# Order of the keys' phase and of its transfers, and which engine makes the weights' low parts in attention

**Profile.** One profiled execution on the slowest core, in us unless ns is written; L12 is line 12 of the kernel. 1 busy time (PEld: TensorE's weight loads), 2 busy tenths in 40 slices (PEclk: granted clock), 3 DMA queues, 4 the chain that ended last, 5 costly groups with the idle time before them and its releaser, 6 DMA issues. The chain is left out here.

```text
span 1097.9 us, 11476 instructions; the slowest of 8 cores (1079.0 to 1097.9 us)
## 1 busy us (share of the span) xinstructions
PE 826.2 (75%) x4118; PEld 591.9 (54%) x4118; DVE 661.2 (60%) x1368; ACT 268.6 (24%) x569; POOL 253.6 (23%) x228
## 2 busy tenths in 40 slices
PE   2899979999999979999999869965354544344454
PEld 2686867778888768888887548941011110011111
DVE  6955456536532126666666746775858686776556
ACT  4486445522312112222222301120101011010000
POOL 1000022213322300000000001743343342534210
PEclk9899989999999969999999989997776676666678
DMA  9817644537234155455445898999999999999994
GB/s 290 286 39 255 184 117 103 155 104 242 77 116 127 46 192 184 175 174 178 173 181 193 277 339 296 331 307 341 342 344 332 337 342 335 338 341 335 337 348 187
DMA packets 56584, 258.04 MB, mean 235 GB/s; under 512 B 14768, under 2 KB 19152, under 8 KB 27728
## 3 DMA queue, kind: packets, MB, share of 16 engines
q0 software_dynamic: 18432, 134.23, 35.7%
q1 hardware_dynamic: 29072, 112.45, 30.7%
q10 hardware_dynamic: 9024, 10.64, 3.9%
HBM read 247.31 MB, written 9.98 MB: 234 GB/s over the span
## 5 line engine op out<-in xcount | busy, mean ns | idle before, releaser
L378 PE MATMUL bank<-act_hi,w_hi 128*128 128x512 f32 x384 | 159.9, 416 | 11.0 <-DVE w_lo L363 10.1
L2347 PE MATMUL bank<-w_raw,mixes 128*64 128x512 f32 x144 | 90.5, 771 | 97.6 <-ACT mixes L2392 71.8
L378 PE MATMUL bank<-act_lo,w_hi 128*128 128x512 f32 x384 | 158.0, 411 | 0.0
L378 PE MATMUL bank<-act_hi,w_lo 128*128 128x512 f32 x384 | 158.0, 411 | 0.0
L2347 PE MATMUL bank<-act_hi_raw,mixes 128*64 128x512 f32 x112 | 77.3, 834 | 96.4 <-ACT mixes L2392 69.0
L404 PEld LDWEIGHTS bank<-act_own,w_raw 128*128 128x128 f32 x768 | 109.0, 198 | 18.0 <-ACT pre_q L1864 6.5
L404 PE MATMUL bank<-act_own,w_raw 128*128 128x64 f32 (+1 forms) x768 | 108.1, 274 | 9.2 <-ACT pre_q L1864 6.3
L2347 PEld LDWEIGHTS bank<-w_raw,mixes 128*64 128x64 f32 x144 | 22.9, 173 | 163.5 <-issue 82.0
L2347 PEld LDWEIGHTS bank<-act_hi_raw,mixes 128*64 128x64 f32 x112 | 19.0, 186 | 150.0 <-ACT mixes L2392 75.8
L378 PEld LDWEIGHTS bank<-act_hi,w_hi 128*128 128x128 f32 x384 | 73.9, 192 | 25.4 <-issue 7.3
L378 PEld LDWEIGHTS bank<-act_hi,w_lo 128*128 128x128 f32 x384 | 73.6, 192 | 13.8 <-issue 1.2
(11 more groups left out here) (372 smaller groups left out, 1549.9 us busy)
## 6 DMA issues: line engine op xcount, KB each, us to landing
w_raw<-in_w_values SPq DMA_DIRECT2D x24, 1024.0 KB, 7.2
w_raw<-in_w_att SPq DMA_DIRECT2D x16, 1024.0 KB, 11.2
w_raw<-in_w_mem_kv SPq DMA_DIRECT2D x8, 1024.0 KB, 12.0
w_raw<-in_w_keys SPq DMA_DIRECT2D x8, 1024.0 KB, 10.2
w_raw<-in_w_mix SPq DMA_DIRECT2D x8, 1024.0 KB, 4.8
w_raw<-in_w_out SPq DMA_DIRECT2D x6, 1024.0 KB, 6.9
w_raw<-in_peer_wq SPq DMA_DIRECT2D x6, 1024.0 KB, 30.6
act_lo_raw<-in_peer_wq SPq DMA_DIRECT2D x4, 1024.0 KB, 23.2
```

Source lines behind the costliest of these rows:

```text
L378: mm = pe.matmul(out, w, x, start=(m == 0), stop=(m == SPLIT_MM - 1))
L2347: mm = pe.matmul(bank[0:OWN, 4 + d, :], mixes[:, e % RING, :], cols(V_PLACES[e % V_SLOTS][0], d), start=False, stop=(e == STEPS - 1))
```

**Starting point.**

| what | value |
|---|---|
| time, median of 3 runs | 1109.15 us (1106.36 to 1113.46) |
| profiled execution, its own time | 1099.8 us |
| its span, slowest core (core 0) | 1097.9 us |
| spans of the 8 cores | 1079.0 to 1097.9 us |
| PE busy in the span | 826.2 us (75%) |
| DVE busy | 661.2 us (60%) |
| ACT, POOL busy | 268.6 and 253.6 us |
| DMA busy, by the page's slices | high at the start, 1 to 6 tenths to the middle, 8 or 9 tenths in the last 18 of 40 slices |

**Computes.**

```python
a_mat = lower + jnp.eye(C, dtype=f32)      # per head and chunk, unit lower triangular
u = lax.linalg.triangular_solve(a_mat, v_beta, left_side=True, lower=True, unit_diagonal=True)
w = lax.linalg.triangular_solve(a_mat, k_beta * jnp.exp(g)[..., None], left_side=True, lower=True, unit_diagonal=True)
...
z = jnp.einsum('bhqd,bhkd->bhqk', qb, kb).astype(jnp.float32) * scale
a = jnp.where(causal, jnp.exp(jax.nn.log_sigmoid(z) + after), 0.0)
```

**Modification.** In the keys' phase DVE makes the four pieces before `lows`, and head 1's `lows` goes behind the columns of head 2; the products of odd heads have a second bank; the zero fill and its tile go. `keep_low` becomes a method, and the last head's store is issued by SP at the start of the attention. The inverses' tensor holds only the diagonal blocks, stored with one transfer. The inverses are loaded as four transfers into a tile that POOL has cleared. SP loads the first head's keys at the values' start and waits for them before it goes on with weights; ACT copies first. DVE runs the first value convolution before it turns the inverse; POOL clears a part of `h1`. In attention `split_lo` moves from POOL to DVE. The last three units of query weights are issued in the next phase.

```diff
 # delta_keys: SP
-            zeros = decay[:, 1, :].unsqueeze(1).to_broadcast([P, GH, T])
-            sp.dma_start(dram["inverses"].rearrange("h p t -> p h t"), zeros).then_inc(core.s_zeroed, 16)
...
-                if h == 2:
-                    keep_low(0)
-                if h > 1:
-                    keep_low(h - 1)
+                for g in {2: (0, 1)}.get(h, (h - 1,) if h > 2 else ()):
+                    sp.wait_ge(s_low, g + 1)
+                    core.keep_low(sp, g)
...
-            keep_low(GH - 1)
 # delta_keys: PE, products
-                if h:
-                    pe.wait_ge(s_low, h)
+                if h > 1:
+                    pe.wait_ge(s_low, h - 1)
...
-                    mm = pe.matmul(chunk(KK_PS, n), chunk(y[:, h % 2, :], n), chunk(k_beta_t, n), start=True, stop=True)
+                    mm = pe.matmul(chunk(kk(h), n), chunk(y[:, h % 2, :], n), chunk(k_beta_t, n), start=True, stop=True)
 # delta_keys: DVE, for h in range(2, GH)
                 if h == 2:
                     lows(0)
-                lows(h - 1)
+                if more:
+                    lower(2)
+                if h > 2:
+                    lows(h - 1)
                 norms(h)
-                if more:
-                    lower(1)
                 columns(h)
-                if more:
-                    lower(1)
+                if h == 2:
+                    lows(h - 1)
 # attention: SP
+            core.keep_low(sp, GH - 1)
             sp.dma_start(norm_w[:, :], dram["att_norm_w"]).then_inc(s_params, 16)
...
-            for h in range(GH):
-                if h in (2, 4, 6):
-                    core.load_unit(sp, VAL0 + 1 + h // 2)
-                for b in range(SQUARES):
-                    sp.dma_start(block_source(dram["inverses"], h, b), block_rows(h, b)).then_inc(s_kept_inverses, 16)
-            core.load_unit(sp, VAL0 + RAW - 1)
+            sp.dma_start(dram["inverses"].rearrange("h b n k i -> (h b n) (k i)"), squares.rearrange("p k i -> p (k i)")).then_inc(s_kept_inverses, 16)
+            for c in range(VAL0 + 2, VAL0 + RAW):
+                core.load_unit(sp, c)
 # attention: DVE (the same two lines go from POOL's list)
                 dve.tensor_scalar(prob[:, :], prob[:, :], inv_sum[:, :], None, ALU.mult).then_inc(s_prob, 1)
+                core.split_lo(dve, unit(s + 1, U_SK) if s + 1 < SH else VAL0)
...
                 invert_blocks(10 * s + 1, min(10 * s + 11, SQUARE - 1))
+                core.split_lo(dve, unit(s + 1, U_SV) if s + 1 < SH else VAL0 + 3)
 # delta_values: load_keys
-            for tile, name in ((inv_t[:, h % 2, :], "inverses"), (low_t[:, :], "lows"), (keys_in[:, h % 2, :], "keys")):
+            eng.wait_ge(s_clear, max(h, 1))
+            for b in range(SQUARES):
+                rows = slice(b * SQUARE, (b + 1) * SQUARE)
+                eng.dma_start(blocks(inv_t[:, h % 2, :])[rows, :, rows], dram["inverses"][h, b].rearrange("n k i -> k n i")).then_inc(s_keys_in[h % 2], 16)
+            for tile, name in ((low_t[:, :], "lows"), (keys_in[:, h % 2, :], "keys")):
                 eng.dma_start(tile, dram[name][h]).then_inc(s_keys_in[h % 2], 16)
 # delta_values: SP
+            load_keys(sp, 0)
+            wait_keys(sp, 0)
             for c in range(VAL0 + RAW, Q0 + 2):
                 core.load_unit(sp, c)
...
-            for c in range(Q0 + 2, UNITS - 1):
+            for c in range(Q0 + 2, UNITS - 3):
 # delta_values: ACT
-            load_keys(act, 0)
-            load_ends(act, 0)
-            act.preload_act_table_set("exp_and_others")
             take(0, V)
             take(0, Q)
+            act.preload_act_table_set("exp_and_others")
+            load_ends(act, 0)
             tanh(0, V)
+            take(0, Z)
             tanh(0, Q)
             square(0)
-            take(0, Z)
 # delta_values: DVE
-            dve.memset(core.h1[OWN:P, :], 0.0).then_inc(s_zero, 1)
+            dve.wait_ge(s_zero, 1)
+            conv(0, V, range(TAPS))
             turn_inverse(0)
-            dve.wait_ge(s_zero, 2)
+            conv(0, Q, range(TAPS))
             dve.wait_ge(s_masks, 3)
-            conv(0, V, range(TAPS))
-            conv(0, Q, range(TAPS))
+            dve.wait_ge(s_rest_zero, 1)
 # delta_values: POOL
+            pool.memset(inv_t[:, :, :], 0.0).then_inc(s_clear, 1)
...
+            pool.wait_ge(s_masks, 3)
+            pool.memset(core.h1[OWN:P, :], 0.0).then_inc(s_rest_zero, 1)
...
+                if h and h + 1 < GH:
+                    pool.wait_ge(s_rstd, h)
+                    pool.memset(inv_t[:, (h + 1) % 2, :], 0.0).then_inc(s_clear, 1)
+                    pool.wait_ge(s_clear, h + 1)
 # mix_out: SP
-            core.load_unit(sp, UNITS - 1)
+            for c in range(UNITS - 3, UNITS):
+                core.load_unit(sp, c)
```

More of the change, by code:

```diff
@@ L265, in open_delta, with keep_low @@
         self.decay_le, self.exp_run = sb("decay_le", [P, GH, OWN]), sb("exp_run", [P, GH, OWN])
-        self.s_lows, self.s_zeroed = ctx.enter_context(self.nc.semaphore("lows_stored")), ctx.enter_context(self.nc.semaphore("inverses_zeroed"))
+        self.s_lows = ctx.enter_context(self.nc.semaphore("lows_stored"))
     def open_low(self, ctx):
         self.low = ctx.enter_context(self.nc.sbuf_tensor("low", [P, T], F32))
+    def keep_low(self, eng, h):
+        eng.dma_start(self.dram["lows"][h], self.low[:, :]).then_inc(self.s_lows, 16)
+        for b in range(SQUARES):
+            rows = slice(b * SQUARE, (b + 1) * SQUARE)
+            eng.dma_start(self.dram["diagonals"][h, b].rearrange("n k i -> k n i"), blocks(self.low[:, :])[rows, :, rows]).then_inc(self.s_lows, 16)
     def gate_weights(self):
@@ L815, in chunk, with kk @@
             return tile[:, n * P:(n + 1) * P]
+        def kk(h):
+            return bank[:, 4 + h % 2, :]
         def kind(k):
@@ L841, in _ @@
             core.load_unit(sp, KEY0 + RAW + 1)
-            sp.wait_ge(s_zero_tile, 1)
-            zeros = decay[:, 1, :].unsqueeze(1).to_broadcast([P, GH, T])
-            sp.dma_start(dram["inverses"].rearrange("h p t -> p h t"), zeros).then_inc(core.s_zeroed, 16)
-            def keep_low(h):
-                sp.wait_ge(s_low, h + 1)
-                sp.dma_start(dram["lows"][h], core.low[:, :]).then_inc(core.s_lows, 16)
-                for b in range(SQUARES):
-                    rows, cols = slice(b * SQUARE, (b + 1) * SQUARE), slice(b * SQUARE, (b + 1) * SQUARE)
-                    sp.dma_start(dram["diagonals"][h, b].rearrange("n k i -> k n i"), blocks(core.low[:, :])[rows, :, cols]).then_inc(core.s_lows, 16)
             for h in range(GH):
@@ L1135, in lows @@
                 for n in range(TB):
-                    ins = dve.scalar_tensor_tensor(out=chunk(core.low, n), in0=chunk(KK_PS, n), scalar=core.key_scale[:, h, n:n + 1],
+                    ins = dve.scalar_tensor_tensor(out=chunk(core.low, n), in0=chunk(kk(h), n), scalar=core.key_scale[:, h, n:n + 1],
                                                    in1=chunk(decay[:, h % 2, :], n), op0=ALU.mult, op1=ALU.mult)
@@ L1289, in unit @@
             return ATT0 + 4 * s + u
-        def block_rows(h, b):
-            first = TB * (SQUARES * h + b)
-            return squares[first:first + TB, :, :]
-        def block_source(table, h, b):
-            rows = table[h][b * SQUARE:(b + 1) * SQUARE, :].rearrange("k (n i) -> n k i", n=TB)
-            return rows[:, :, b * SQUARE:(b + 1) * SQUARE]
         own = core.act_own[:, :, PAD:PAD + OWN]
@@ L2645 @@
     dram["run_rows"] = nc.dram_tensor("run_rows", (TB * GH, P), F32).ap()
-    dram["diagonals"] = nc.dram_tensor("delta_diagonals", (GH, SQUARES, TB, SQUARE, SQUARE), F32).ap()
-    for name in ("keys", "key_ends", "lows", "inverses"):
+    for name in ("diagonals", "inverses"):
+        dram[name] = nc.dram_tensor("delta_" + name, (GH, SQUARES, TB, SQUARE, SQUARE), F32).ap()
+    for name in ("keys", "key_ends", "lows"):
         dram[name] = nc.dram_tensor("delta_" + name, (GH, P, T), F32).ap()
```

17 lines of the change are left out of this document (6 added, 11 removed).

**Predicted.** TensorE was taken as full in attention and head loop, DMA engines in the experts' stage, leaving seams and keys' stage. Terms summed to 31.7 us, off the median 1109.15: 1077.5, written 1078; range 1072 to 1094.

**Effect.** Faster: a run takes 3.3% less time than it did.

The changed kernel takes 1074.18 us (median of four runs) beside 1108.91 of the kernel before (1106.36 to 1113.46): 34.7 us faster, where 31.7 were forecast. The ratios leave out a run that a lower clock of some cores made clearly longer, here one of 1090.02 us with 0.863 on cores 6 and 7. The three others are 1071.62 to 1076.40, with a median of 1071.97; the ratio is 0.967, with a 95% interval of 0.958 to 0.976. Measured again in a later session, the two stood at 1075.03 (median of three runs) and 1097.61: ratio 0.979 (0.974 to 0.985), 22.6 us.

The account below looks back on a forecast made before the run.

Parts of the forecast that it names:

- Keys' stage (11.9 + 2.0): Keys' stage: TensorE's waits for low parts (10.1 us) and products' tile (1.8) go, plus 2.0 us of clock.
- Keys to attention (1.7 + 1.5): Phase's end before attention: moving head 7's store cuts TensorE's pause from 2.6 to 0.91 us; clock gives 1.5 more.
- Attention (0): Attention: moving eight low parts from GpSimd to VectorE costs nothing, as TensorE is full there.
- Attention to values (11.1): Start of the values' stage: the queries' square sums come at 394.5 instead of 405.6 us, 11.1 us sooner.
- The lower bound of 4.4: Start of the values' stage: only 4.4 us won if TensorE's own work stays slow, 16.7 us from 384.4.
- Loop over the heads (-1.0): Loop over the value heads: six transfers instead of three and GpSimd memsets lose 1 us, bounds 0 to 4.9.
- Values to the output block (2.8 + 1.7): Start of the output block: moving query weights cuts TensorE's 3.71 us pause by 2.8 us; clock gives 1.7 more.
- The rival of the tail: Before the gathers: query weights' transfers, not the scores, set the gathers, so 4.5 us go; 1082 us, chance 0.08.
- The pieces do meet GpSimd's mask: Rival, keys' stage: moved pieces slowed beside GpSimd's masking, four waits return, 5.4 us; 1083 us, chance 0.12.
- The keys don't land late: Rival, values' start: keys still land late through small pieces or the boundary transfer, 6.7 us less; 1084 us, chance 0.10.
- VectorE is no bound in the attention: Rival, attention: VectorE becomes the bound, all 18.3 us on the path, gain only 13.4; 1096 us, chance 0.08.
- nor ScalarE's issue one in the loop: Rival, head loop: ScalarE's four more transfers per head cost up to 38 us over seven heads; 1115 us, chance 0.07.

Follow-up runs that it names:

- the order alone: Kernel before with only the keys' stage reordered: low pieces right behind the silu, two product banks, head 1's low tile behind the columns; 1084.87 us, ratio 0.990.
- the bank for Z: Changed kernel with the first head's Z projection in a free bank, Q's convolution and silu ahead of the inverse's turn; 1072.19 to 1087.85 us, called unusable.
- head 1's low tile later: Changed kernel with head 1's low tile made behind head 3's convolution and decays instead of ahead of them; 1076.14 to 1088.82 us.
- the last experiment: Changed kernel with two halves for the keys' low tile and a free bank for the first head's Z projection; 1071.45 to 1075.05 us, ratio 0.975.

**Why the prediction was right, and where it wasn't.**

**Keys' stage (11.9 + 2.0).** The waits named are gone, and the removal is shown by the order alone. The step that failed is "TensorE's own stream, which then has no wait left": the tile of head 1, put behind the columns, takes its wait for the store from the pieces and lays it on the next convolution, 1.0 to 1.9 us on seven cores. On core 0 that was hidden by its longest wait before, 4.7 us, where five cores have 2.5 to 3.5; so 15.7 were measured with the phase's end on core 0, and 13.4 in the mean. That mean is a high one: over seven profiles with this stage as changed it is 10.9 to 13.4. The order alone and the phase's end give 8.2 and 1.6 of it. The zero store, put at 0, goes in the changed kernel only, and no run goes without it alone, so whether the rest is its doing or chance isn't shown.

**Keys to attention (1.7 + 1.5).** Right: the pause is 0.97, and undoing the step brings it back on every core, with the clock's part on six of eight.

**Attention (0).** Right: undone, it changes nothing.

**Attention to values (11.1).** The order of events was right, and the turn of the inverse comes 7.2 us after the attention's last matmul on core 0, sooner than the 9.4 forecast. The step that failed is TensorE's own work "at the full clock": behind the pause of 1.72 us the clock falls on all eight cores, in an experiment behind one of 0.98 on five, and that work, not the chain behind the keys, ends last. It took 12.0 us from the restart where about 8.6 were taken; at the full clock it takes 7.4 (cores 3 to 5 with the bank for Z). From the attention's end to the square sums it is 13.7 on core 0, not 12.0; and the other cores started from less, 21.9 to 24.5 before on six of them, so their mean is 7.0. The lower bound of 4.4 was mis-sized too. The 16.7 us that it took for this work hold a wait of TensorE for ScalarE's copy of Z, which stood behind the keys and which the change moves forward:

```profile
401.45 0.70 PE L404 MATMUL bank<-act_own,w_raw 128*128 128x67 f32 x2 [2.85 <-ACT pre_z L1864]
```

So 9.4 us were won on core 0 though the work stayed slow. The choice of the upper value "since the weights now wait" isn't borne out: without that wait the turn comes 0.2 us later.

**Loop over the heads (-1.0).** Mis-sized: the price is 0, up to ten transfers per head. The six clears took 0.52 us each, not 0.8, beside a VectorE product of 0.69, which took as long before the change, without them. The sentence from the Trainium skill (SBUF — State Buffer, Who interferes with whom) gave 0 for the clears, and so it came. The case that it speaks of, two inputs in SBUF, doesn't arise beside them: this product reads one of its inputs from PSUM.

**Values to the output block (2.8 + 1.7).** This step failed for the kernel, though not for the core it was read from: the pause of 3.71 was core 0's alone. The rival of the tail put the price at the wrong place. But the end is 2.7 us longer in the mean once the stages ahead are shorter; what makes it longer isn't shown.

**The base.** The forecast took the median of the first runs, 1109, less a gain read from one execution at 1099.8. In the later sessions, but for one run of 1170.52, 20 of 24 runs of the kernel before lie between 1092 and 1098.4 us and four between 1105 and 1109. In each of the four, two neighbouring cores show a granted clock of 0.855 to 0.866, the six others 0.875 to 0.892, and one of the two ends 6.6 to 10.9 us behind the next core. The four of the first comparison are all at 1106 or above; the spans and clocks of their cores aren't on record, so that they were of this kind stays open. What such a pair loses is seen with head 1's low tile later, where cores 0 and 1 had it: TensorE's clock in the keys' stage, in a stretch of core 0 and of core 2 (columns as in the earlier trace rows):

```profile
150.00:200.00 50.00, 50.00 (x221) 42.45 (x221) 35.54 (x73) 23.16 (x71) 14.13 (x12) 0.81 0.64 142
```

```profile
150.00:200.00 50.00, 48.94 (x245) 40.81 (x245) 37.13 (x81) 26.74 (x85) 13.65 (x12) 1.00 0.52 160
```

So the forecast's 1078 lay near 1074 in part by luck. Its base was 11.5 to 14 us above the medians of the later sessions, and its gain 11.5 us too large for a typical core; from 1097.61 the same sum would have given 1066, where 1075 was measured. The sum fits the slowest core of before, with misses that cancel.

**The rivals.** The pieces do meet GpSimd's mask (2.4 to 2.5 us for the pair on cores 1 and 4) and hold up nothing. The keys don't land late. VectorE is no bound in the attention, nor ScalarE's issue one in the loop.

**What to carry to other kernels.**

Where the metric is the slowest of several cores, read each term of a sum on the other cores too: a pause that one core has alone is a matter of chance, and taking it away narrows the spread more than it moves the mean. When a wait is moved off one chain, look up what is queued behind its new place, and whether the tile it waits for could have a second half. A pause at a phase's end costs its own length and, at some seams, the clock for some microseconds behind it. At the start of the values' stage after the change that was the larger part: 10.6 to 12.3 us from the restart to the square sums where 7.4 are enough at the full clock, behind a pause of 1.72.

**What the runs showed of the hardware.**

The same pause of 0.98 us at the same place was followed by the full clock on three cores and by the lower one on five, and in the last experiment on one and on seven. Behind the pauses of 0.97 and 1.06 at the two other seams the clock stayed up, in all 80 cores of ten profiles at either. A pause of 2.5 to 2.6 us at the start of the attention was followed by the lower clock on 28 of 32 cores. So the length of the pause alone doesn't decide.

A GpSimd memset of 1.80 us held a one-input VectorE instruction until its own end, 1.31 us instead of 0.21, on all eight cores, while products with one input in PSUM beside the loop's memsets kept their 0.69. The Trainium skill (SBUF — State Buffer, Who interferes with whom) states that a `tensor_scalar` can take the ports that VectorE shares with GpSimd, and that whoever comes first blocks the other; the trace agrees with that too.

The store of a head's low tile, five transfers, landed 3.5 us after its first issue on core 4 of the changed kernel (143.08 to 146.55), 6.6 on core 1 (145.19 to 151.80), and 12 on core 2 of the keys' order alone (142.32 to 154.25). A wait for a store varied far more from core to core than any engine's work in these rows.
